# Five stages of a two-layer transformer kernel, merged from four program blocks into one

### What is the reference?

```python
def hybrid_layer(x, norm_g, w_in, ...):
    h = rms_norm_2(x, norm_g)
    proj = h @ w_in
    (q, kc, vc, ks, vs, kw, vw, gl, g_nsa, rwkv_in, g_rwkv) = _split(proj, IN_SIZES)
    o_nsa = nsa_mixer(q, kc, vc, ks, vs, kw, vw, gl, ...)
    o_nsa = o_nsa * jax.nn.silu(g_nsa.astype(jnp.float32))
    o_rwkv = rwkv7_mixer(rwkv_in, shift_mu, ...)
    o_rwkv = o_rwkv * jax.nn.silu(g_rwkv.astype(jnp.float32))
    mix = jnp.concatenate([o_nsa, o_rwkv], axis=-1).astype(x.dtype)
    return x + mix @ w_out

def reference(x, ...):
    x = first_block(x, p, g_pre_mix, w_in, ...)
    return second_block(x, norm_g_2, w_in_2, ...)
```

### Which lines change?

All five stages become generators: the part ahead of `yield` sets up semaphores and plans, the part behind it emits the instructions, now all into one block. The barriers between the stages are replaced by waits on semaphores. Two pieces of the mix's weights are split at the end of the input stage, ScalarE casting them ahead of its last two evictions and VectorE lowering them behind its last splits. The stream's tiles start at bank 1. In the opening of attention the first swap has no woven steps behind it, so that two swaps stand ahead of the first steps; the sum of steps stays 32. The rest of the diff is indentation and is left out here.

```diff
-        input_phase(k)
-        stream_phase(k)
-        nsa_phase(k)
+        phases = [phase(k) for phase in (input_phase, stream_phase, nsa_phase, gates_phase, rwkv_phase)]
+        for phase in phases:
+            next(phase)
         with nc.Block() as block:
             k.block = block
-            gates_phase(k)
-            rwkv_phase(k)
+            for phase in phases:
+                next(phase, None)
...
-    def __init__(self, k, name, readers, banks=4):
-        self.k, self.readers, self.banks = k, readers, banks
+    def __init__(self, k, name, readers, banks=4, first=0):
+        self.k, self.readers, self.banks, self.first = k, readers, banks, first
...
-        return self.k.bank(n % self.banks, width)
+        return self.k.bank((n + self.first) % self.banks, width)
...
# input_phase
+    k.in_last = [(tiles.emptied["a"], tiles.rank[n]) for n in (N - 3, N - 2, N - 1)]
...
-    with nc.Block() as block:
+    yield
+
+    block = k.block
...
# input_phase, ScalarE
             a.dma_start(kept_gates[:, 0, 6:8], keep_io[:, 0, 6:8]).then_inc(k.gates_in[3], 16)
+        a.wait_ge(k.hi_ready, k.stream_pieces.base)
+        k.stream_pieces.split_ahead(a, 0, most=2)
             evict(N - 2)
             evict(N - 1)
...
# input_phase, VectorE
             for i in range(8):
                 split_branch(i)
+        v.wait_ge(k.lo_ready, k.stream_pieces.base)
+        k.stream_pieces.lower(v, 2)
...
# stream_phase
-    tiles = Tiles(k, "st", [reader(s, m) for _, _, _, s, m in plan])
+    tiles = Tiles(k, "st", [reader(s, m) for _, _, _, s, m in plan], first=1)
...
     pieces = Pieces(k, tiles.filled, [split_of(st, h, s, m) for st, h, _, s, m in plan])
+    k.stream_pieces = pieces
...
# stream_phase, TensorE
                 tiles.may_fill(pe, n)
+            if n in (0, 1, 3):
+                pe.wait_ge(*k.in_last[min(n, 2)])
...
# nsa_phase
+    k.attended, k.attended_last = av_mm, len(slot_of)
+    k.turned, k.turned_last = t_mm, len(chunks)
...
+    k.mixed, k.mixed_last = mixed, len([u for u in unit_order if u[0] != "win"])
...
# nsa_phase, TensorE
             for i in range(12):
                 swap(i)
-                weave((3, 3, 2, 3, 3, 2, 2, 2, 2, 2, 2, 6)[i])
+            weave((0, 3, 3, 4, 3, 3, 2, 2, 2, 2, 2, 6)[i])
...
# gates_phase, SyncE
+        sp.wait_ge(k.attended, k.attended_last)
         back(raw["gnsa"], "gnsa", gnsa_in)
         back(wdad[:, :, cols(0)], "wdad", wdad_in)
         sp.dma_start(k.view(CP_AT, CD_N), io["consts_d"]).then_inc(k.cp_in, 16)
+        sp.wait_ge(k.turned, k.turned_last)
...
# gates_phase, ScalarE
         w0, a0, kk_ = k.const("decay_w0_2"), k.const("iclr_a0_2"), k.const("k_k_2")
+        a.wait_ge(k.mixed, k.mixed_last)
```

More of the change, by code:

```diff
@@ new lines, in _, with project, score @@
+    @block.gpsimd
+    def _(g):
+        pieces.lower(g)
+    @block.tensor
+    def _(pe):
+        pe.wait_ge(k.ca_in, 16)
+        for t in range(KT):
+            pe.wait_ge(sq_ready, t + 1)
+            pe.matmul(k.bank(4), k.const("ones"), squares[t % 3], start=t == 0, stop=t == KT - 1).then_inc(sq_used, 1)
+        def project(n):
+            h, s, m = dense[n]
+            tiles.may_fill(pe, n)
+            pieces.ready(pe, n)
+            pairs = []
+            for t in range(KT):
+                wait = (h_ready, KT * h + t + 1) if (s, m) == ("q", 0) else None
+                if s == "v":
+                    p = pieces.of_tile[n][t // 4]
+                    w = slice((t % 4) * 256, (t % 4 + 1) * 256)
+                    tok = slice((m % 4) * P, (m % 4 + 1) * P)
+                    pairs.append(((H[h][:, t, tok], H[h][:, KT + t, tok]),
+                                  (pieces.hi(p)[:, w], pieces.lo(p)[:, w]), wait))
+                else:
+                    p = pieces.of_tile[n][0]
+                    w = slice(t * P, (t + 1) * P)
+                    pairs.append(((pieces.hi(p)[:, w], pieces.lo(p)[:, w]), (H[h][:, t], H[h][:, KT + t]), wait))
+            three_passes(pe, tiles.bank(n, 256 if s == "v" else HALF), pairs).then_inc(tiles.filled, 1)
+            if n == at[0, "q", 3]:
+                pe.wait_ge(sums_ready, 1)
+                pe.matmul(k.bank(5), k.const("ones"), acc, start=True, stop=True).then_inc(ss_done, 1)
+        def score(n):
+            p, i, c = chunks[n]
+            w = width[n]
+            if n:
+                pe.wait_ge(beta_ready, 2 * n)
+            for e in range(2):
+                out = pe.matmul(k.bank(3 + e, w), q[rows(e), p, i * P:(i + 1) * P],
+                                kk[rows(e), p, 512 * c:512 * c + w], start=True, stop=not first[n],
+                                skip_group_check=True)
+            if first[n]:
@@ L544, in values @@
[L544 to L556, removed]
@@ new lines, in score, with turn, values @@
+            out.then_inc(z_ready, 1)
+        def turn(n):
+            if n:
+                pe.wait_ge(turn_read, 2 * n)
+            for e in range(2):
+                pe.wait_ge(w_ready, 2 * n + e + 1)
+                for kt in range(width[n] // P):
+                    out = pe.transpose(k.bank(5 + e)[:, kt * P:(kt + 1) * P],
+                                       beta[n % 2][:, e, kt * P:(kt + 1) * P], k.const("ident"))
+                out.then_inc(turn_mm, 1)
+        def values(n):
+            p, i, c = chunks[n]
+            pe.wait_ge(turn_read, 2 * n + 2)
+            if n and group[n] != group[n - 1]:
+                pe.wait_ge(o_read, group[n])
+            for kt in range(width[n] // P):
+                for e in range(2):
+                    out = pe.matmul(k.bank(7)[rows(e), (i % 4) * P:(i % 4 + 1) * P],
+                                    vv[:, 4 * c + kt, (2 * p + e) * HD:(2 * p + e + 1) * HD],
+                                    turned[2 * (n % 2) + e][:, kt * P:(kt + 1) * P],
+                                    start=first[n] and kt == 0, stop=last[n] and kt == width[n] // P - 1,
+                                    skip_group_check=True)
+            out.then_inc(av_mm, 1)
@@ new lines, in _, with step, scale_x, lower_x @@
+    @block.vector
+    def _(v):
+        k.vec.inc(v.memset(k.eps, EPS))
+        v.memset(k.gn_eps, GN_EPS)
+        k.vec.inc(v.memset(u[:, 0:2], 0.0))
+        def step(ins):
+            v.wait_ge(k.vec.sem, k.vec.inc(ins))
+        def scale_x(h, t):
+            return v.scalar_tensor_tensor(whole[h][:, KT + t], k.xT[:, t, cols(h)], k.const("g_pre_mix")[:, t:t + 1],
+                                          rstd, ALU.mult, ALU.mult)
+        def lower_x(t):
+            v.wait_ge(hi_ready, t + 1)
+            v.tensor_tensor(H[0][:, KT + t], whole[0][:, KT + t], H[0][:, t].bitcast(F32), ALU.subtract
+                            ).then_inc(h_ready, 1)
+        def split_branch(i):
+            x, lo = ((o, o_lo), (yc, yc_lo))[i // 4]
+            split_tile(k, v, branches[:, i], lo[:, i % 4, cols(0)], x[:, i % 4, cols(0)]).then_inc(k.branch_ready, 1)
+        wc = k.const("w_conv").rearrange("p (j m) -> p j m", j=3)
+        def take(n):
+            h, s, m = dense[n]
+            if tiles.readers[n] != "v":
+                return
+            tiles.may_read(v, n)
+            here = u[:, 2 + h * HALF:2 + (h + 1) * HALF]
+            if s == "cc":
+                v.wait_ge(tiles.emptied["a"], tiles.rank[at[h, "cu", m]])
+                tiles.read(v.tensor_tensor(here, tiles.bank(n), here, ALU.mult), n)
+                if h == 1:
+                    v.wait_ge(tiles.emptied["v"], tiles.rank[n])
+                    step(v.tensor_scalar(yc[:, m], u[:, 2:S + 2], wc[:, 2, m:m + 1], None, ALU.mult))
+                    step(v.scalar_tensor_tensor(yc[:, m], u[:, 1:S + 1], wc[:, 1, m:m + 1], yc[:, m], ALU.mult, ALU.add))
+                    v.scalar_tensor_tensor(yc[:, m], u[:, 0:S], wc[:, 0, m:m + 1], yc[:, m], ALU.mult,
+                                           ALU.add).then_inc(conv_done, 1)
+            else:
+                v.wait_ge(conv_done, m + 1)
+                tiles.read(v.tensor_tensor(yc[:, m, cols(h)], tiles.bank(n), yc[:, m, cols(h)], ALU.mult), n)
+        def weigh(n):
+            w, now, after = width[n], keep[n % 2], keep[(n + 1) % 2]
+            if first[n]:
+                step(v.memset(now[:, :, w:w + 1], 1.0))
+            for e in range(2):
+                v.wait_ge(keep_ready, 2 * n + e + 1)
+                back = now[:, e, 0:w + 1][:, ::-1]
+                step(v.tensor_tensor_scan(back, back, back, 1.0, ALU.mult, ALU.min))
+                if e == 1 and not last[n]:
+                    step(v.tensor_copy(after[:, :, width[n + 1]:width[n + 1] + 1], now[:, :, 0:1]))
+                v.wait_ge(beta_ready, 2 * n + e + 1)
+                x = beta[n % 2][:, e, 0:w]
+                v.tensor_tensor(x, x, now[:, e, 1:w + 1], ALU.mult).then_inc(w_ready, 1)
+        def take_o(g):
+            v.wait_ge(av_mm, group_end[g] + 1)
+            v.tensor_copy(o[:, g // 2, cols(g % 2)], k.bank(7)).then_inc(o_read, 1)
```

(338 more changed lines are left out.)

1602 lines of the change are left out of this document (587 added, 1015 removed).

### What does the profiler show before the change?

The page is one execution under the profiler, slowest core; times in us unless marked ns, Lnnn a source line. Parts: engine busy times, 40 slices in busy tenths (PEclk is TensorE's granted clock), DMA queues, the critical chain, the costliest instruction groups (busy, mean ns, idle before and its releaser), DMA issues. The chain is left out here.

```text
span 2716.7 us, 43740 instructions
## 1 busy us (share of the span) xinstructions
PE 2626.4 (97%) x18158; PEld 2071.8 (76%) x18158; DVE 1415.5 (52%) x2278; ACT 1050.5 (39%) x1923; POOL 401.7 (15%) x351
## 2 busy tenths in 40 slices
PE   7999999999999999999999999989999999999998
PEld 4887777777778888878888777866776777788777
DVE  6354443336676433354333576355567655655754
ACT  2142323323345432354334444324444545443531
POOL 3411111100000000000000000021012100356654
PEclk8999999999999999999999999999999999999999
DMA  3200012124422222222223223522111242100032
GB/s 146 93 32 32 32 51 78 63 97 178 155 86 90 100 97 93 93 93 93 93 93 109 78 78 142 201 98 89 44 47 48 86 167 88 69 19 18 19 125 93
DMA packets 45940, 238.36 MB, mean 88 GB/s; under 512 B 4272, under 2 KB 4400, under 8 KB 24240
## 3 DMA queue, kind: packets, MB, share of 16 engines
q1 hardware_dynamic: 37968, 209.35, 21.4%
q10 hardware_dynamic: 7776, 26.22, 2.5%
HBM read 205.40 MB, written 30.15 MB: 87 GB/s over the span
## 5 line engine op out<-in xcount | busy, mean ns | idle before, releaser
L362 PE MATMUL ps<-parts,parts 128*128 128x512 f32 (+2 forms) x7896 | 1811.2, 390 | 28.4 <-DVE parts L684 12.8
L362 PEld LDWEIGHTS ps<-parts,parts 128*128 128x128 f32 x7896 | 1450.0, 189 | 380.8 <-issue 42.5
L341 DVE TENSOR_TENSOR parts<-ring,parts 128x1024 fp32r<-128x1024 f32 x240 | 296.4, 1238 | 218.7 <-ACT parts L325 218.4
L325 ACT CAST parts<-ring 128x1024 fp32r<-128x1024 f32 x244 | 253.8, 1044 | 195.3 <-PE ps L362 137.2
L341 POOL TENSOR_TENSOR parts<-ring,parts 128x1024 fp32r<-128x1024 f32 x64 | 159.1, 2489 | 470.0 <-DVE parts L325 470.0
L1899 POOL TENSOR_TENSOR phase_data<-phase_data,stream 128x512 f32<-128x512 f32 x12 | 17.3, 1443 | 1248.0 <-PE ps L1431 1248.0
L722 DVE TENSOR_TENSOR_SCAN stream<-stream 128x513 f32<-128x513 f32 (+3 forms) x96 | 93.6, 975 | 194.9 <-ACT stream L631 194.6
L1126 DVE TENSOR_TENSOR parts<-phase_data,parts 128x512 fp32r<-128x512 f32 (+1 forms) x110 | 77.1, 701 | 195.1 <-ACT parts L1057 170.0
L1617 ACT ACTIVATE stream<-stream,phase_data 128x640 f32<-128x640 f32 (+7 forms) x128 | 93.5, 732 | 84.5 <-DVE phase_data L1823 84.0
L1193 DVE TENSOR_TENSOR phase_data<-phase_data,ps 128x512 f32<-128x512 f32 x48 | 33.0, 688 | 118.8 <-PE ps L362 118.8
L1054 ACT ACTIVATE phase_data<-ps 128x512 f32<-128x512 f32 x64 | 38.3, 598 | 144.6 <-PE ps L362 144.2
(11 more groups left out here) (340 smaller groups left out, 3022.9 us busy)
## 6 DMA issues: line engine op xcount, KB each, us to landing
ring<-in_weights SPq DMA_DIRECT2D x159, 1024.0 KB, 4.9
raw_keep<-phase_scratch SPq DMA_DIRECT2D x21, 256.0 KB, 2.4
normed<-gates_keep ACTq DMA_DIRECT2D x1, 4096.0 KB, 13.4
stream<-in_xT ACTq DMA_DIRECT2D x2, 2048.0 KB, 9.4
x_keep<-stream ACTq DMA_DIRECT2D x1, 4096.0 KB, 13.3
h_keep<-parts SPq DMA_DIRECT2D x1, 4096.0 KB, 18.0
parts<-h_keep SPq DMA_DIRECT2D x1, 4096.0 KB, 13.8
out_T<-stream SPq DMA_DIRECT2D x16, 256.0 KB, 2.1
```

The source lines that it names most:

```text
L325: cast(self.hi(p), self.whole(p)).then_inc(self.k.hi_ready, 1)
L341: g.tensor_tensor(self.lo(p), self.whole(p), self.hi(p).bitcast(F32), ALU.subtract).then_inc(self.k.lo_ready, 1)
L362: last = pe.matmul(out, a, b, start=i == 0 and a is ah and b is bh, stop=i == len(pairs) - 1 and a is al)
```

### How fast was the old version?

| | |
|---|---|
| median of three runs | 2718.5 us |
| profiled execution | 2718.51 us, span 2716.7 us |
| TensorE, matmuls | 2626.4 us busy, 97% |
| VectorE | 1415.5 us busy, 52% |
| ScalarE | 1050.5 us busy, 39% |
| GpSimd | 401.7 us busy, 15% |
| DMA | 238.36 MB, 88 GB/s over the span |

### Faster or slower?

About level: a run takes 0.34% less time than it did.

The changed kernel takes 2708.0 us (median of six runs, 2706.7 to 2710.6) against 2717.6 us (six runs) of the kernel before: 9.6 us less, ratio 0.9966 with a 95% interval of 0.9957 to 0.9976. The forecast was 2711.9 us with a range down to 2708.5, so the direction was right and the gain was larger than the range allowed.

A forecast was written before the change was run, and what follows sets the result against it. TensorE was taken to bound the kernel almost everywhere (busy 97%), so only its boundary idle could be regained: 3.4 + 2.6 + 0.6 = 6.6 us. From 2718.5 us this gave 2711.9 us, between 2708.5 and 2715.0 with 8 in 10.

The forecast's parts named there:

- The gap between input and stream: Between input and stream TensorE idles 3.41 us; with two pieces split under the last input tiles, all should go.
- The barrier ahead of the gates: Between attention and gates TensorE waits 2.61 us for the barrier; its removal gives 2.6 us, and nothing takes that back.
- Attention's opening: Between stream and attention, a start about 1.3 us earlier, of which 0.7 us is given back, so 0.6 us stay.
- The 1.3 us: At the start of attention, the second woven tile was estimated to start about 1.3 us earlier.
- The change can give back only what TensorE idles at the boundaries: At the three removed program boundaries, only TensorE's idle can be regained, 6.6 us in all; TensorE is busy 97% elsewhere.
- The start, 2718.5 us: Whole kernel before the change: the time from which the forecast subtracted its gain of 6.6 us.
- The strongest way to the other side: In attention's opening, earlier SyncE and GpSimd issue crowds lowering and ring loads; the 2.81 us wait grows, to about 2721 us.
- The chances: For the whole kernel: faster 0.72, within 0.2% 0.24, slower 0.04; 8 in 10 for the range 2708.5 to 2715.0 us.

### Why the prediction had the direction right and the gain too small

The main cause of the 9.6 us (2717.6 to 2708.0 us): TensorE no longer stands idle at two seams, and it also keeps its full clock behind them. Each of the two idles (3.41 us between input and stream, 2.61 us between attention and gates) was followed by 3.4 us at 1.2 instead of 2.4 GHz, worth 1.7 us. So by the rows the first seam cost 5.1 us and the other 4.3 us, together 9.4. With both idles put back by other means, and everything still in one block, the kernel took 2717.2 us against 2717.4 us of the kernel before: nothing else in the change moves the time by more than the runs can tell, some 2.5 us. That kernel had 3.02 + 2.24 = 5.3 us of idle again and was 9.2 us slower than the changed one, so idle alone does not account for it.

- *The gap between input and stream gives all of its 3.41 us.* Right. TensorE runs through the seam in one row. The missing barrier alone does not do it: with the pieces split late in one block, 3.02 us of idle remained and the kernel took 2713.4 us, 5.4 more. Whether the early split would have done it with the barriers kept is not shown.
- *The barrier ahead of the gates gives 2.6 us, and nothing takes it back.* Right for the idle: the first tile follows attention's last matmuls at once. A wait put in its place alone brought 2.24 us of idle and 2711.4 us, 3.4 more.
- *Attention's opening keeps 0.6 us: a start about 1.3 us earlier, of which an added step gives back 0.7.* The chain was read rightly: the chain of waits of the changed kernel runs from the second woven tile over the ring load (1785.08, 5.06 us), cast, lowering and windows to the hidden layer at 1799.36. The size was 0.3 instead of 0.6 us, as the lead over the kernel before grew from 7.7 to 8.0 us across the stretch. The 1.3 us was the wrong part: counted from the stream's end, the second woven tile starts 0.1 us earlier (12.57 against 12.65 us behind it), the sixth swap inside it 0.8 us earlier (17.9 against 18.7), and with the added step the tile ends 0.1 us earlier. With the old order of swaps and steps the kernel took 2708.7 us, no measurable difference.
- *The change can give back only what TensorE idles at the boundaries, so the sum is 3.4 + 2.6 + 0.6 = 6.6 us.* Here it failed. It counted the idle and put what follows an idle at nothing, without a reason: the granted clock of before was 0.83 over the 10 us behind either seam, (1 - 0.83) x 10 = 1.7 us each, 3.4 in all. With them and 0.3 for the opening the sum would have been 3.4 + 2.6 + 0.3 + 3.4 = 9.7 us, against 9.6 measured. That it agrees to 0.1 us is partly luck, since drops elsewhere moved too. The two drops behind the seams stood in the trace of the kernel before.
- *The start, 2718.5 us.* This was the median of three runs; six runs gave 2717.6. So 0.9 of the 3.9 us between the forecast of 2711.9 and the measured 2708.0 us lie in the start and 3.0 in the gain.
- *The strongest way to the other side, crowded transfers and a later second tile, 2721 us.* It did not come. The second hidden layer starts 8.0 us earlier, and the wait ahead of it is 2.66 instead of 2.81 us.
- *The chances.* Faster by over 0.2% had 0.72, and the gain was 0.34%; the range ended 0.5 us above the measured time. Both lack the same term.

That the drops at the seams come from the idle is shown by a pair of profiles: with TensorE waiting 2.24 us ahead of the gates the clock read 0.83 over the next 10 us; with the same wait filled by ten matmuls whose result is thrown away it read 1.00, and the time was 2709.9 instead of 2711.4 us. The intervals of these two times overlap, so the 1.7 us at a seam rest on the profiles. Filling the idles of the kernel before at both seams likewise took the clock behind them from 0.83 to 1.00. The Trainium skill (TensorE: Matmul & The Clock Gate, "What's actually happening") describes 1.2 GHz as the default of an idle TensorE and 2.4 GHz as what activity releases. The trace agrees in its two levels: 0.5 and 1 of the granted clock, the lower one behind idles (0.50 from 1528 to 1530 us and 1.00 from 620 to 622 us in the kernel before).

What stays open: the profiled execution after is 10.5 us shorter, not 9.6, since drops elsewhere fell differently (1.6 us less behind a norm at 1524, 1.7 less behind a wait at 1698, one more at 2336). Behind the same wait of about 3.5 us for that norm, the drop was 6.8 us long in the kernel before and in the two that took about as long (idles filled; one block with the idles put back), 3.4 us in the changed kernel and in three of its variants, and absent with the pieces split late (granted clock 0.83, 0.91 and 1.00 from 1516 to 1536 us). Whether this follows from the earlier start of the stage or varies from execution to execution, single profiles can't tell; so some 2 us of the 9.6 may have come with these drops (2.0 us were gained between 618 and 1764 us). Putting back the two idles one at a time gave 5.4 + 3.4 = 8.8 of the 9.6 us; the rest is within the scatter of the runs, some 2 us either way.

### What carries over to other kernels?

In this kernel an idle of 2 to 3 us on an otherwise busy TensorE often cost 1.7 us more than its length. So read the granted clock behind each gap and add what is missing to the sum. Look for what ends the gap before the program structure is blamed. In one block with the same idles the kernel took 2717.2 us, as before. The gain came from splitting the next stage's first operands in the shadow of the last tiles, and from waiting ahead of the gates only for what the next tile reads.

### What did the runs show that was not expected?

The wait that is followed by a drop is not settled by its length alone. Waits of 1.37 and 0.77 us in a row in the recurrence left the clock at 1.00 in the kernel before (2346 us) and were followed by 0.83 in the changed kernel (2334 us). A wait of about 2.7 us for the windows of the compression was followed by a drop in the kernels before and after (0.83), and by none with the old order of steps (1.00), where a wait of 2.58 us had been followed by one 30 us earlier. Even behind a wait of 3.5 us for a norm at 1520 us one of the eight profiles has no drop. And twenty added matmuls removed two drops without making the kernel measurably faster or slower (2716.2 against 2717.7 us, ratio 0.9987 to 1.0004); in its profile, taken on the slowest of eleven executions, two other drops stand, one of them ahead of all the added work.
